# One-hot products for slots 2 and 4, and the normed rows written out after slot 4

## The diff under test

`by_products` now holds for all slots from 1 to 5, so slots 2 and 4 are gathered by products too, with only the 64 columns of `Gm` that a light slot has; their numbering and their two reads go. `fetches_to` counts from slot 6 on. POOL waits for `gather_done` to reach 12, that is until slot 5's tokens are gathered near the end of slot 4, before it writes the normed rows to DRAM. Reads for slots 6 and 7 stay.

```diff
 def by_products(s):
-    return isinstance(s, int) and 0 < s < LOOP and not is_light(s)
+    return isinstance(s, int) and 0 < s < LOOP

 def fetches_to(s):
     if isinstance(s, int):
         return sum(not by_products(i) for i in range(1, s + 1))
-    return s - PLAN.count("W")
+    return s - (LOOP - 1)
...
+            pool.wait_ge(gather_done, 2 * LOOP)
             for b in range(NB):
                 pool.wait_ge(xn_ready[b], 1)
                 pool.dma_start(xrows[b * P:b * P + P, :], xn[:, b, :]).then_inc(rows_out, 16)
...
                         if by_products(s):
                             for b in range(NB):
-                                i = pe.matmul(gather_place(j, k), xn[:, b, f:f + P], Gm[:, b, :], start=b == 0, stop=b == NB - 1)
+                                i = pe.matmul(big[j][:, 1, rows * k:rows * k + rows], xn[:, b, f:f + P], Gm[:, b, 0:rows],
+                                              start=b == 0, stop=b == NB - 1)
...
-                        elif t == 4:
+                        elif t == 4 and not by_products(s + 1):
                             pe.wait_ge(rows_ready, fetches_to(s + 1))
```

## The program it belongs to

```python
def moe_ffn(h, router, w1, w3, w2):
    logits = (h @ router).astype(jnp.float32)
    top_v, top_i = lax.top_k(logits, TOP_K)          # TOP_K = 2 of N_EXPERTS = 8
    top_w = jax.nn.softmax(top_v, axis=-1)
    gates = jnp.sum(jax.nn.one_hot(top_i, N_EXPERTS, dtype=jnp.float32) * top_w[..., None], axis=-2)
    y = gates[..., 0:1] * swiglu(h, w1[0], w3[0], w2[0])
    for e in range(1, N_EXPERTS):
        y = y + gates[..., e:e + 1] * swiglu(h, w1[e], w3[e], w2[e])
    return y
```

## The kernel as it stood

| | before |
|---|---|
| median of 3 runs | 1474.32 us (1473.0 to 1475.22) |
| the profiled execution's own time | 1474.21 us |
| its span (first to last instruction) | 1472.0 us |
| PE busy | 1450.8 us, 99% of the span, 7294 matmuls |
| DVE, ACT, POOL busy | 911.9, 727.3, 34.6 us |
| DMA moved | 473.98 MB, 322 GB/s over the span |

### Its profile

How to read it: one execution, slowest core, us unless ns; L and a number is a source line. 1 busy time by engine, 2 the same in 40 slices (tenths; PEclk the granted TensorE clock), 3 DMA queues, 4 the chain that set the end, 5 groups by cost and what they waited for, 6 DMA issues and landing times.

```text
span 1472.0 us, 18698 instructions
## 1 busy us (share of the span) xinstructions
PE 1450.8 (99%) x7294; PEld 1066.6 (72%) x7294; DVE 911.9 (62%) x940; ACT 727.3 (49%) x784; POOL 34.6 (2%) x47
## 2 busy tenths in 40 slices
PE   9999999999999999999999999999999999999997
PEld 8888888888888888853588734688634888888533
DVE  5857775665667676750398810798502998998502
ACT  5464645544453646530377500777202876877301
POOL 2000000000000000000000000000000000001000
PEclk9999999999999999999999999999999999999999
DMA  9654455565565555999999999999999999999996
GB/s 335 216 170 158 148 185 165 188 200 182 191 220 172 172 172 193 371 397 414 427 426 426 394 415 426 427 427 417 426 427 426 427 426 427 427 404 379 366 427 285
DMA packets 115086, 473.98 MB, mean 322 GB/s; under 512 B 7980, under 2 KB 32688, under 8 KB 72000
## 3 DMA queue, kind: packets, MB, share of 16 engines
q1 hardware_dynamic: 111040, 460.11, 79.9%
q0 software_dynamic: 3392, 12.13, 2.5%
q10 hardware_dynamic: 576, 0.61, 0.1%
HBM read 470.72 MB, written 3.15 MB: 322 GB/s over the span
## 4 chain that ended last, share of the span: by engine, by line
PE 91%; DMA 4%; ACT 2%; DVE 2%; SPq 1%; issue 1%; DVEq 0%; ACTq 0%
PE big L2076 14%; PE big L2081 14%; PE big L2077 14%; PE big L2723 12%; PE big L2449 5%; PE small L2076 5%; PE small L2077 5%; PE small L2081 5%; PE small L2723 4%; DMA eraw<-experts 4%; PE small L2165 3%; PE big L2458 3%; PE big L2137 1%; PE big L2144 1%; PE big L2138 1%; SPq L791 1%
## 5 line engine op out<-in xcount | busy, mean ns | idle before, releaser
L1448 DVE TENSOR_TENSOR elo<-eraw,ehi 128x2048 fp32r<-128x2048 f32 x168 | 379.9, 2288 | 31.5 <-ACT ehi L1166 23.1
L1166 ACT ACTIVATE ehi<-eraw 128x2048 fp32r<-128x2048 f32 x164 | 314.4, 1921 | 122.8 <-PE big L2081 62.1
L1345 DVE TENSOR_TENSOR wlo<-raw,whi 128x2048 fp32r<-128x2048 f32 (+1 forms) x101 | 229.2, 2278 | 114.3 <-ACT whi L930 112.7
L930 ACT ACTIVATE whi<-raw 128x2048 fp32r<-128x2048 f32 (+1 forms) x100 | 189.7, 1904 | 131.7 <-PE big L2081 71.4
L2723 PE MATMUL big<-eraw,he 128*64 128x512 f32 (+1 forms) x1000 | 191.7, 539 | 0.5 <-DVE he L1985 0.5
L2076 PE MATMUL big<-ehi,hehi 128*128 128x512 f32 x448 | 176.5, 394 | 1.1 <-ACT ehi L1163 1.1
L2077 PE MATMUL big<-ehi,helo 128*128 128x512 f32 x448 | 174.5, 390 | 0.0
L2723 PEld LDWEIGHTS big<-eraw,he 128*64 128x64 f32 x1000 | 70.1, 137 | 113.7 <-issue 104.5
L2076 PE MATMUL big<-whi,hboth 128*128 128x512 f32 (+1 forms) x384 | 151.9, 396 | 0.0
L2077 PE MATMUL big<-whi,hboth 128*128 128x512 f32 (+1 forms) x384 | 149.0, 388 | 0.0
L2033 DVE TENSOR_TENSOR hid<-hid,big 128x512 f32<-128x512 f32 (+1 forms) x16 | 9.9, 621 | 195.3 <-PE big L2723 195.3
(11 more groups left out here) (401 smaller groups left out, 1899.6 us busy)
## 6 DMA issues: line engine op xcount, KB each, us to landing
eraw<-experts SPq DMA_DIRECT2D x331, 1024.0 KB, 16.8
raw<-ffn_w SPq DMA_DIRECT2D x33, 1024.0 KB, 5.1
raw<-w_gate SPq DMA_DIRECT2D x24, 1024.0 KB, 5.0
raw<-w_in SPq DMA_DIRECT2D x19, 1024.0 KB, 5.2
raw<-w_branch SPq DMA_DIRECT2D x12, 1024.0 KB, 4.9
raw<-w_o SPq DMA_DIRECT2D x8, 1024.0 KB, 6.0
extra<-experts SPq DMA_DIRECT2D x5, 1024.0 KB, 10.6
raw<-w_in SPq DMA_DIRECT2D x4, 896.0 KB, 10.1
```

The lines of the kernel that those rows point to most:

```text
L930: act.activation(whi[u % HI][:, 0:kt, 0:cols], raw[u % RAW][:, 0:kt, 0:cols], ACT.Copy).then_inc(hi_ready, 1)
L1166: act.activation(ehi[HI_OF[n]][:, :], eraw[n % RING][:, :], ACT.Copy).then_inc(ehi_ready, 1)
L1345: dve.tensor_tensor(wlo[u % RAW][:, 0:kt, 0:cols], raw[u % RAW][:, 0:kt, 0:cols], whi[u % HI][:, 0:kt, 0:cols].bitcast(F32), ALU.subtract) ...
L1448: dve.tensor_tensor(elo[n % RING][:, :], eraw[n % RING][:, :], ehi[HI_OF[n]][:, :].bitcast(F32), ALU.subtract).then_inc(elo_ready, 1)
```

## Timing with the edit

The edit hardly moved the run time (+0.21%).

The changed kernel takes 1477.24 us (median of 10 runs, 1476.22 to 1480.14), the kernel before 1474.15 us in the runs beside them (10 runs, 1472.72 to 1475.22). The ratio is 1.0021, with a 95% interval of 1.0013 to 1.0029: slower, by 3.1 us, where +3.5 was forecast. The profiled execution of the changed kernel took 1476.98 us, 2.77 more than the one before.

What follows compares the result with a forecast made beforehand. PE and DMA were both taken as near their limits, DMA setting PE at slot 5's start. DMA's way, +2.34 - 1.5 + 2.66 = +3.5 us, outweighs PE's +1.0: 1474.2 + 3.5 = 1477.7 us, range 1475.0 to 1479.6.

Steps and rivals of the forecast that it cites:

- The bound: Inside slot 4 and at slot 5's start PE waits for loads, 3.7 us, nearly all DMA costs it before the last slot.
- The products: In slots 1 and 3, 32 records take 3.7 us; less transposes and numbering, PE gains 2.34 us of work per slot.
- The rival in which the columns set the pace: In slots 1 and 3 the products take 1.89 us, half as long: +1.7 us, 1475.9 us; chance 0.10.
- The reads: Removing slot 1's read brings nothing; removing slot 3's, in the saturated stretch, gives loads 1.5 us, other end 0.86.
- The write: Moved to slot 4's end, ahead of slot 5's first load, it costs loads 2.66 us; its early removal brings nothing.
- The rival that hides it: The write's packets pass behind slot 5's first loads, only PE's way counts: +1.0 us, 1475.2 us; chance 0.18.
- the rival of a dearer write: At slot 4's end the write costs loads 4.2 us instead of 2.66: +5.0 us, 1479.2 us; chance 0.14.
- that no load is waited for inside slot 4: In the changed profile PE waits for no load inside slot 4, where it waited three times, 1.5 us in all.
- slot 5's first load, +4.6 against +3.5: At slot 5's start, DMA's way delays the first load by +2.34 - 1.5 + 2.66 = +3.5 us.
- that the tail moves with PE: In the last slot the chain starts from PE's time, so the end shifts as PE does at slot 5.

Runs made afterwards that it cites:

- the write alone: Kernel before plus a second 1 MB write of the normed rows, to an unread tensor, once slot 5's tokens are gathered: 1477.95 us, ratio 1.0028.
- products in slot 3 alone: Against the kernel before, only slot 4 is gathered by products, formed in slot 3; slot 2 read, write before slot 0: 1472.18 us, ratio 0.9972.
- products for slot 2 alone: Against the kernel before, only slot 2 is gathered by products, formed in slot 1; slot 4 read, write before slot 0: 1476.02 us, ratio 1.0010.
- second early write: Kernel before plus a second write of the normed rows to a spare tensor, right behind the first, before slot 0: 1474.8 us, ratio 1.0006.
- before with a longer warm-up: Kernel before with its 3 wide warm-up products replaced by 23 narrow ones: 1480.99 us, ratio 1.0041.
- early write: Changed kernel with the normed rows written before slot 0 again, all products kept: 1475.5 us, ratio 1.0001.
- later write: Changed kernel with the write held back until PE has ended unit 12 of slot 5: 1474.88 us, ratio 1.0001.
- the same with a longer warm-up: Kernel with products for slot 4 only and the write early, its 3 wide warm-up products replaced by 17 narrow ones: 1476.92 us, ratio 1.0013.

## Looking back

### Why the prediction came out right, point by point

*The bound.* Right up to slot 7: DMA holds PE up at one place, the end of slot 4 and the start of slot 5, and the write and the products in slot 3 act there: slot 4 took 85.08 us before, 85.21 in the changed kernel, 88.38 with the write alone, 82.42 with products in slot 3 alone.

*The products.* Right. The timeline of PE in slot 1 of the changed kernel (start, us, line, out<-in, shapes, count), and the 128-column products of slot 4 for comparison:

```profile
831.20 3.68 PE L2609 MATMUL big<-Gm,xn 128*128 128x64 f32 x32
...
1123.31 3.84 PE L2609 MATMUL big<-Gm,xn 128*128 128x128 f32 x32
```

32 records with half of the columns take 3.68 us by their row. Counted as the forecast did, from the low products (830.29) to the next unit's (836.62) and less 2.72 us for a plain unit, it is 3.61, where 3.7 was forecast; the slots grew by 2.26 and 2.22 where 2.34 was forecast. The rival in which the columns set the pace falls. By the table of the Trainium skill ("TensorE: Matmul & The Clock Gate", section "Back-to-back issue gap") an estimated 1.7 us would have come out; here the measurement decides against it.

*The reads.* That the one in slot 1 brings little or nothing is shown by the products for slot 2 alone (+1.33 to +2.40 in the stretch for 2.22 of work). What the one in slot 3 is worth can be read from the landings of loads in all ten traces. The time from the landing of slot 3's first load to that of slot 5's first, 84 loads later (before: 927.80 to 1136.75), sorts by slot 4's read and the late write alone:

| slot 4's rows read | write at the end of slot 4 | kernels | us |
|---|---|---|---|
| yes | no | before; slot 2 alone; second early write; before with a longer warm-up | 208.95; 209.05; 208.94; 209.06 |
| no | no | early write; later write; slot 4 alone; the same with a longer warm-up | 207.45; 207.42; 207.45; 207.45 |
| no | yes | the changed kernel | 209.97 |
| yes | yes | second write at the late point | 211.23 |

Kernels with the same parts agree within 0.12 us here, so the read is worth 1.56 us (209.00 less 207.44); 1.5 was forecast, with 0.86 as the other end.

*The write.* Place and mechanism right, the size nearly: issued at 1127.45 by the changed kernel's POOL row below, 1128.5 forecast; 2.56 us of packets, 2.66 forecast; 2.53 us on slot 5's first load by the table, 2.23 in the kernel with the write alone; free when early. The rival that hides it falls by the whole loss coming back with the write alone, the rival of a dearer write (4.2 us) by the table, though its +5.0 lies nearer to the +4.6 of this one trace.

```profile
1127.45 1.08 POOL L867 DMA_DIRECT2D xrows<-xn  x2 [590.18 <-PE big L2609]
```

*Wrong: that no load is waited for inside slot 4.* The sum let all of the write fall on slot 5's first load. In the changed kernel's timeline PE waits 1.50 us for a load still needed in slot 4, and then again at slot 5:

```profile
1138.42 1.94 PE L2725 MATMUL small<-eraw,last 128*64 128x512 f32 x8 [1.50 <-DMA eraw<-experts]
1142.12 0.47 PE L2077 MATMUL big<-ehi,hehi 128*128 128x512 f32 x1 [1.77 <-ACT ehi L1164]
```

The write's first packets meet loads that slot 4 still needs and that were nearly late already. This wait adds nothing at slot 5. PE goes on there 4.41 us after the landing of its first load in both kernels (1136.75 to 1141.16 before, 1140.90 to 1145.31 now), so the wait takes earlier what would have been paid at slot 5 anyway.

*Not in the sum: slot 5's first load, +4.6 against +3.5.* The term rests on 2.34 - 1.5 + 2.66, and all three came out near that, so none of them is the reason. The surplus stands already at slot 3's first load, ahead of the read and of the write: it lands 281.74 us after slot 0's start in the changed kernel, 278.15 before, +3.59 where the products explain 2.3. The kernel with the later write does the same work up to there, and its load is at +2.42 (+2.39 with the early write). These are ACT's first splits of slot 3 in the changed kernel (slot 0 begins at 649.19) and with the later write (650.20):

```profile
930.96 1.06 ACT L1164 ACTIVATE ehi<-eraw 128x1024 fp32r<-128x1024 f32 x1 [1.42 <-DMA eraw<-experts]
```

```profile
930.79 1.06 ACT L1164 ACTIVATE ehi<-eraw 128x1024 fp32r<-128x1024 f32 x1 [0.29 <-DMA eraw<-experts]
```

In the five kernels that leave slots 0 to 2 as they were it is at +0.93 to +1.96. So single executions with the same slots 0 to 2 differ by 1 to 2 us ahead of slot 3, the profile before is the earliest of its kind, and about 1.2 us of the changed kernel's +4.6 are such a difference; what makes it stays open.

*Wrong: that the tail moves with PE.* Slot 7 gave 1.31 us back, which no step foresaw: the tail was read as starting from PE, and its two waits for loads were left out of it. The chain that ended last went through a load there; in the changed kernel no load is left in it in slot 7. The cause is open, as told above.

The total came out right (+2.8 in the profiled execution and +3.1 by the medians, +3.5 forecast), in part because the last two, +1.1 and -1.31, nearly cancel. What the runs show is the sign, the mechanism and the sizes of the read and the write; the closeness of the sum is partly luck. The write hidden, forecast at +1.0, has +1.03 and +1.02 in the stretches of the kernels with the early and the later write against the profile before, and nothing (-0.04 and -0.05) against that of the second early write, so that figure is not confirmed.

### What to carry to other kernels

A transfer is priced by the slack of the loads that it passes: the same megabyte cost 2.2 to 2.5 us where each load came just in time, and nothing at the beginning or 47 us later, so look for the place where the consumer has no waits behind it before you move one. Work added to the busiest engine is free only as far as it eats a wait that comes later with nothing that ties the two together in between: 2.2 us in slot 3 were, with the read that they replace, more than paid back, the same in slot 1, ahead of a full ring, were not. When a change has several parts, time each by itself; here one of them made the kernel faster (0.9972), and the others hid it.

### What the runs showed of the hardware

- An fp32 product with 128x128 weights costs nearly the same with 64 moving columns as with 128: 3.68 and 3.84 us for 32 records, 0.115 and 0.120 us each. Halving the columns saved 0.005 us of each record.
- The same record took 0.219 us (10.08 us for 46) in the longer warm-up. It isn't that its products share their weights and their place: the 16 records of transposes right behind it, with other operands, took 3.62 us, and 1.91 in the kernel before. So far as these two groups show, PE as a whole ran at about half its pace there. The window row of that stretch says 1.00 for the clock, but the trace holds no clock record before 14.9 us of that run, so the clock of the warm-up isn't shown.
- GpSimd's transfers don't wait behind the loads that SyncE queued: 9.3 us to landing, and 26.4 us for the loads beside them, in the full queue at the end of slot 4.
- Per byte, the indirect read of 64 rows costs the loads more than the plain write. 0.26 MB held slot 5's first load up by 1.56 us, where its packets take 0.86 us and its bytes an estimated 0.6 us at 427 GB/s; 1.05 MB of write cost 2.23 to 2.53 us, where the bytes take an estimated 2.46 us.
